# Opening of a feed-forward layer: order of VectorE's weight split and GpSimd's roots

**Trace summary.** One profiled execution on the slowest core, in us unless ns is written; L12 is line 12 of the kernel. 1 busy time (PEld: TensorE's weight loads), 2 busy tenths in 40 slices (PEclk: granted clock), 3 DMA queues, 4 the chain that ended last, 5 costly groups with the idle time before them and its releaser, 6 DMA issues.

```text
span 1350.3 us, 17591 instructions
## 1 busy us (share of the span) xinstructions
PE 1291.1 (96%) x7034; PEld 1105.2 (82%) x7034; DVE 918.5 (68%) x1274; ACT 713.0 (53%) x1074; POOL 54.8 (4%) x80
## 2 busy tenths in 40 slices
PE   5999999999999878999999999999998998999997
PEld 5998778888888667888888877888888996888886
DVE  4967565766666676666667856766666896776665
ACT  5765444654445654554445544544446664554443
POOL 0000000100001400100000001000000000100000
PEclk9999999999999989999999999999999998999999
DMA  6453235455554411455555633555554321455551
GB/s 243 157 184 128 94 111 201 156 197 188 191 188 147 155 59 55 142 210 187 187 188 180 221 138 137 182 189 189 191 189 158 110 78 63 156 187 187 203 189 60
DMA packets 30785, 215.17 MB, mean 159 GB/s; under 512 B 3552, under 2 KB 3808, under 8 KB 5488
## 3 DMA queue, kind: packets, MB, share of 16 engines
q1 hardware_dynamic: 30704, 214.05, 45.0%
HBM read 212.99 MB, written 1.05 MB: 159 GB/s over the span
## 4 chain that ended last, share of the span: by engine, by line
PE 88%; DVE 5%; ACT 4%; POOL 1%; issue 1%; DMA 0%; SPq 0%; POOLq 0%; ACTq 0%; DVEq 0%
PE pb L428 23%; PE pb L399 15%; PE pb L401 14%; PE pb L400 14%; PE pb L430 11%; PE pb L953 3%; PE pb L405 2%; DVE wlo L1476 2%; ACT both L1020 1%; ACT whi L1016 1%; ACT arena L1020 1%; DVE arena L1480 1%; POOL st L2171 1%; PE pb L793 1%; DVE both L1489 1%
## 5 line engine op out<-in xcount | busy, mean ns | idle before, releaser
L1476 DVE TENSOR_TENSOR wlo<-raw,whi 128x2048 fp32r<-128x2048 f32 (+3 forms) x205 | 456.9, 2230 | 225.4 <-ACT whi L1016 225.2
L428 PE MATMUL pb<-both,whi 128*128 128x512 f32 x1344 | 477.0, 399 | 0.0
L1016 ACT ACTIVATE whi<-raw 128x2048 fp32r<-128x2048 f32 (+2 forms) x201 | 380.4, 1896 | 84.1 <-PE pb L401 81.6
L430 PE MATMUL pb<-both,wlo 128*128 128x256 f32 x1344 | 377.3, 281 | 0.0
L399 PE MATMUL pb<-whi,both 128*128 128x512 f32 (+1 forms) x754 | 298.2, 396 | 10.5 <-DVE both L1489 4.5
L428 PEld LDWEIGHTS pb<-both,whi 128*128 128x128 f32 x1344 | 252.5, 188 | 62.4
L401 PE MATMUL pb<-whi,both 128*128 128x512 f32 (+1 forms) x754 | 293.7, 390 | 0.0
L400 PE MATMUL pb<-wlo,both 128*128 128x512 f32 (+1 forms) x754 | 293.3, 389 | 0.0
L430 PEld LDWEIGHTS pb<-both,wlo 128*128 128x128 f32 x1344 | 253.8, 189 | 1.5
L1020 ACT ACTIVATE arena<-pb 128x256 f32<-128x256 f32 (+1 forms) x248 | 102.8, 427 | 259.7 <-PE pb L430 164.6
L399 PEld LDWEIGHTS pb<-whi,both 128*128 128x128 f32 x754 | 142.4, 189 | 43.1 <-issue 6.7
(11 more groups left out here) (121 smaller groups left out, 989.0 us busy)
## 6 DMA issues: line engine op xcount, KB each, us to landing
raw<-d_ws SPq DMA_DIRECT2D x196, 1024.0 KB, 4.9
raw<-d_ws SPq DMA_DIRECT2D x3, 768.0 KB, 4.3
arena<-d_c SPq DMA_DIRECT2D x1, 1060.0 KB, 4.9
xt<-d_x SPq DMA_DIRECT2D x2, 512.0 KB, 4.1
arena<-d_rows SPq DMA_DIRECT2D x2, 512.0 KB, 5.0
out<-arena SPq DMA_DIRECT2D x2, 512.0 KB, 2.6
raw<-d_ws SPq DMA_DIRECT2D x1, 640.0 KB, 3.8
c<-d_c SPq DMA_DIRECT2D x1, 385.0 KB, 5.0
```

The costliest lines, as they stand in the source:

```text
L428: e.matmul(b[:, :], wh[:, k, fs], both[:, k, :], start=k == 0, stop=k == 7, skip_group_check=True)
L430: m = e.matmul(b[:, 256:512], wl[:, k, fs], ahi[:, k, :], start=False, stop=k == 7, skip_group_check=True)
L1016: e.activation(whi[:, n % NH, 0:width(n)], raw[:, n % NR, 0:width(n)], ACT.Copy).then_inc(*sig("act.hi", f"hi{n}"))
L1476: e.tensor_tensor(wlo[:, n % NH, a:b], raw[:, n % NR, a:b], f32(whi[:, n % NH, a:b]), ALU.subtract).then_inc(*sig("dve.lo", f"lo{n}"))
```

**Old kernel.**

| what | before |
|---|---|
| median of 3 runs | 1353.84 us (1353.11 to 1364.42) |
| profiled execution: its own time | 1352.12 us |
| profiled execution: span | 1350.3 us |
| TensorE busy | 1291.1 us (96% of the span) |
| VectorE busy | 918.5 us (68%) |
| ScalarE busy | 713.0 us (53%) |
| GpSimd busy | 54.8 us (4%) |
| mean granted TensorE clock | 0.989 |
| share of the chain that ended last | TensorE 88%, VectorE 5%, ScalarE 4%, GpSimd 1% |

**Computes.**

```python
def rms_norm(x, w):
    xf = x.astype(jnp.float32)
    y = xf * lax.rsqrt(jnp.mean(xf * xf, axis=-1, keepdims=True) + NORM_EPS)
    return (y * w.astype(jnp.float32)).astype(x.dtype)
...
def swiglu(h, w_gate, w_up, w_down):
    return (jax.nn.silu(h @ w_gate) * (h @ w_up)) @ w_down
...
        x = x + swiglu(rms_norm(x, ffn_norm[i]), w_gate[i], w_up[i], w_down[i])
```

**Change tried.** VectorE's two sums of squares move ahead of the second half of the up chunk's split. GpSimd waits for both sums and forms both tiles' roots in one scaling and one power over two columns. VectorE's next whole split (2048 columns) moves from ahead of the gate's adds and the diagonals to behind them, and the diagonals move behind the gate's adds. In ScalarE's program the conversion in block 10 moves ahead of the wait for that block's product; in the other blocks it stands there already.

```diff
@@ ScalarE, ffn_stage
-                        if j < 10:
-                            hi(CHUNK[f"down{f}", j - 1] + 2 if j else CHUNK[f"gate{f}", 1] + 2)
+                        hi(CHUNK[f"down{f}", j - 1] + 2 if j else CHUNK[f"gate{f}", 1] + 2)
                         e.wait_ge(*at(f"f{f}.h{j}"))
...
-                    if j == 10:
-                        hi(CHUNK[f"down{f}", 9] + 2)
@@ VectorE, opening
                 fill_x(key, s, gname, g0, range(4, 8))
+                for t in range(2):
+                    sum_squares(key, s, t)
                 if s % 2:
                     lo(n, 1024, 2048)
-                for t in range(2):
-                    sum_squares(key, s, t)
@@ VectorE, ffn_stage
-                        if j != 1:
+                        if j > 1:
                             lo(CHUNK[f"gate{f}", j] + 2)
-                        if j == 0:
-                            for t in range(2):
-                                e.wait_ge(*at(f"r{s}.{t}"))
-                                ts(key, [f"f{f}.dg"], ffn.dg[:, 128 * t:128 * t + 128], ident, st[:, 4 + t:5 + t], ALU.mult)
                         add_halves(f"f{f}.g{j}", ffn.gr)
                         if j == 0:
+                            e.wait_ge(*at(f"r{s}"))
+                            for t in range(2):
+                                ts(key, [f"f{f}.dg"], ffn.dg[:, 128 * t:128 * t + 128], ident, st[:, 4 + t:5 + t], ALU.mult)
+                            lo(CHUNK[f"gate{f}", 0] + 2)
                             e.wait_ge(*at(f"f{f}.rb.gone"))
@@ GpSimd
+            def rstd_both(f):
+                s = 2 * f + 1
+                e.wait_ge(*at(f"ss{s}.1"))
+                rstd(f"pool.ffn{f}", f"r{s}", st[:, 4:6], 1024)
+
             ssd_stage()
-            rstd_x(*rstds[0])
+            rstd_both(0)
...
```

More of the change, by code:

```diff
@@ L2225, in mla_stage @@
                      T.ra4, T.rb4, "heads.rope")
-            rstds = [("pool.ffn0", 1), ("pool.ffn1", 3), ("pool.ffn2", 5), ("pool.ffn3", 7)]
+            def rstd_both(f):
+                s = 2 * f + 1
+                e.wait_ge(*at(f"ss{s}.1"))
+                rstd(f"pool.ffn{f}", f"r{s}", st[:, 4:6], 1024)
             ssd_stage()
-            rstd_x(*rstds[0])
+            rstd_both(0)
             mla_stage()
-            rstd_x(*rstds[1])
+            rstd_both(1)
             rstd_x("pool.ret", 4)
@@ L2237, in pool_program @@
                 power("pool.ret", f"rr{t}", vv)
-            rstd_x(*rstds[2])
+            rstd_both(2)
             rstd_x("pool.conf", 6)
@@ L2244, in pool_program @@
                 power("pool.conf", f"cr{t}", vv)
-            rstd_x(*rstds[3])
+            rstd_both(3)
             rstd_x("pool.end", 8)
```

**Estimate beforehand.** TensorE, busy 96% of the span, was taken to bound the kernel; removing its wait at four openings, 0.75 to 0.9 us each, saves about 3 to 3.6 us, giving 1350.4 us, 8 times in 10 between 1348.5 and 1353.0.

**Outcome.** The edit saved 0.53% of the run time.

The changed kernel took 1346.0 us (median of 13 runs, 1344.44 to 1349.94) against 1353.29 us of the kernel before: ratio 0.9947, 95% interval 0.9927 to 0.9967. The range of the prediction began at 1348.5 us.

What follows compares the result with a forecast made beforehand.

Steps and rivals of the forecast that it cites:

- GpSimd held during VectorE's half split: In each feed-forward opening: if GpSimd is again held during that split, roots and diagonals still come before TensorE wants them.
- both roots near 244.5: First opening: with the sums leaving some 1.1 us earlier, GpSimd has both tiles' roots ready near 244.5.
- the diagonals near 245.7: First opening: VectorE's diagonals, behind the gate's adds, ready near 245.7, before TensorE wants them, so the whole wait goes.
- The 2048-column split: VectorE's split in the opening: done about 2 us later, its weights wanted some 5 us after that, so nothing given back.
- ScalarE's earlier conversion: At j = 10: it fits into a wait for VectorE and frees nothing that TensorE waits for.
- The rival: Openings: GpSimd's power holds VectorE's half split by 1.9 us; 1.1 us lost, 0.75 us won each, about 1355.2 us; no separate chance.
- the sum's term for an opening: TensorE's removed wait for the diagonals: 0.75 us at each of four openings, to 0.9 us with refilling, about 3 to 3.6 us.

**Why the prediction was wrong in its size and right in its mechanism.**

**The main cause.** In the kernel before, TensorE ran dry once in each of the four feed-forward openings, because the diagonals with the tokens' roots came late. The change takes that wait away: the first product of an opening and the broadcast product lay 10.31 us apart and now lie 9.41 us apart, 0.90 us in each of four layers. Moving VectorE's 2048-column split and the diagonals behind the gate's adds gives it alone (ratio to the kernel before 0.9971, 0.995 to 0.9991), and the early sums with joint roots alone give it too (0.9968, 0.994 to 0.9996).

**What held.** The forecast had GpSimd held during VectorE's half split, both roots near 244.5, the diagonals near 245.7 and no wait left. The trace has 244.67, 245.93 and none; TensorE wanted the diagonals at 247.34, 1.4 us later (the forecast's "over a second" must mean a microsecond). The 2048-column split ended at 248.13 instead of 246.05, TensorE began on its weights at 250.55, and nothing downstream paid for it. ScalarE's earlier conversion was said to free nothing: with it put back the kernel took 1348.81 us beside 1348.84 us of the changed one, and alone it took 1352.02 us beside 1352.14 us of the kernel before.

**The rival.** The way to a slower kernel was that GpSimd's power would hold VectorE's half split by 1.9 us. In the changed kernel the half split takes 1.22 us as before, with GpSimd's scaling beside it; the power starts only behind it. The nearer test is the kernel with the early sums and joint roots alone, where the power starts 0.08 us ahead of the 2048-column split: the split takes 2.29 us there, as without it.

**The step that failed** is the sum's term for an opening, "0.75 us ... to 0.9 us with TensorE's refilling, about 3 to 3.6 us", as the whole gain. Up to the broadcast an opening was worth that term's upper end, 0.90 us. But each layer gained a further 0.34 us behind the broadcast (165.40 us to 165.06 us up to the layer's last gate or up product), which the forecast put at nothing: there pairs of matmuls come every 347 ns instead of every 353 ns for some 14 us. Together that is 1.24 us a layer and 5.0 us in four, a ratio of 0.9963, which lies in the interval of every timing of a kernel without the wait. Nothing in the rows on which the forecast was built showed this pace, and its cause stays open: all twenty openings traced without the wait have it, but with ScalarE's move alone, where all four waits are still there, two of four layers show it as well.

**The rest of the miss.** The result lies 4.4 us under the forecast. The layers explain 1.6 us of it (5.0 against the forecast's 3.4), and 0.5 us is the base: the forecast subtracted from 1353.84 us, a median of 3 runs, and 13 runs have 1353.29 us. The remaining 2.3 us do not come from the feed-forward layers; they hold the spread of executions. On that occasion 8 of 13 runs of the changed kernel had a mean granted clock of 0.989 or more, and it took 1346.0 us; in a second timing 2 of 12 had, and it took 1348.84 us against 1352.14 us, 3.3 us apart instead of 7.3. That this second figure lies inside the forecast range is luck too: at the median a lower clock gives back part of the 5.0 us. Over all timings 37 of 57 runs without the wait have a mean clock of 0.987 or less, against 10 of 48 of the kernel before, and the medians are 3.5 us apart. The forecast had no term for this, and why the clock moved stays open.

**The range** was too narrow for how far executions of one kernel lie apart. The changed kernel ran from 1344.44 to 1351.09 us. Its two traces, 1347.1 and 1343.5 us of span, agree in the openings to 0.1 us and differ in the mixing layers, by 1.6 us ahead of the first opening alone, where the granted clock fell in one and not in the other (0.83 and 1.00 from 148 to 158 us). Among runs of one mean granted clock, 0.990, the medians before and after are 4.9 us apart (1350.26 to 1345.33), near what the traces have.

**Why the root came late before.** In the kernel before, the first power started 0.08 us behind VectorE's 2048-column split and took 2.63 us, to 0.4 us past that split's end, and so in all four openings (2.62 to 2.63 us); with the split behind the diagonals the same power took 0.56 us. With the early sums and joint roots alone the power started 0.08 us ahead of the split and took 0.70 us, which is what a two-column power takes with VectorE elsewhere. Between these two, which of them starts first decided how long the power took.

The Trainium skill, "SBUF — State Buffer", section "SBUF: two separate sides", says that VectorE and GpSimd share a pair of SBUF ports as an exclusive lock, taken for a whole instruction by whichever starts first, and that a VectorE instruction with two SBUF inputs contends for it with a GpSimd instruction that reads SBUF. For a GpSimd instruction that starts second, the traces agree: 2.63 us beside the split, 0.56 us without. For the other direction they do not show it: a split that started 0.08 us behind a 0.70 us power took 2.29 us, as it does elsewhere.

**What to carry to other kernels.**

A short job on GpSimd that everybody waits for should not be started just behind a long VectorE instruction that reads two SBUF tensors: move the long instruction behind it, or start the short one first; either was enough here. Price a removed wait by the distance of the bottleneck engine's own records on both sides of it (10.31 to 9.41 us), which is more than the idle time in front of one instruction (0.75 us). A comparison of runs at one mean clock leaves out any difference in the clock itself, so give it beside the medians of all runs (here 4.9 and 3.5 us). Look at several traces of one kernel before giving a range of a third of a per cent.

**What the runs showed of the hardware.**

Beside VectorE's 2048-column split a GpSimd power took 2.63 us when it started 0.08 us behind the split and 0.70 us when it started 0.08 us ahead of it. The same matmul pairs run at either 353 or 347 ns at a granted clock of 1.00, for some 14 us at a time; what sets it is not known. Executions of one unaltered kernel lie up to 6.6 us apart for the changed kernel, with mean granted clocks of 0.985 to 0.991, and up to 17 us for the kernel before (1348.48 to 1365.62 us, 0.976 to 0.990): in some stretches of the mixing layers the granted clock fell from 2.4 to 1.2 GHz for a part of the time (mean 0.83 from 148 to 158 us in one execution of the changed kernel, 1.00 there in another), and in which of them differs from one execution to the next. In the fourth mixing layer TensorE idled for 5.1 us in every trace, and the mean clock from 1114 to 1134 us was 0.83 in the two kernels with the wait in the openings and 0.74 or 0.75 in the five traces without.
